# Spreading a 31-tap convolution in other portions over VectorE's program of a two-layer hybrid attention and expert step

**Profiler page.** The page is one execution under the profiler, slowest core; times in us unless marked ns, Lnnn a source line. Parts: engine busy times, 40 slices in busy tenths (PEclk is TensorE's granted clock), DMA queues, the critical chain, the costliest instruction groups (busy, mean ns, idle before and its releaser), DMA issues.

```text
span 1019.3 us, 21067 instructions
## 1 busy us (share of the span) xinstructions
PE 885.9 (87%) x9007; PEld 640.6 (63%) x9009; DVE 420.9 (41%) x920; ACT 339.3 (33%) x766; POOL 166.4 (16%) x170
## 2 busy tenths in 40 slices
PE   5599798967579999999979998999668999998896
PEld 3288556855346766665556973688545676665565
DVE  1348986255123322222145798733543222222214
ACT  2357226141112332322236641533212233232223
POOL 4000200021402222222300002002011122222330
PEclk9699989977789999999997998998788999999999
DMA  9945846653999999999972496575299999999961
GB/s 343 342 153 184 354 166 232 232 210 143 411 370 415 400 382 407 399 411 396 322 219 83 129 351 259 171 256 203 81 367 369 341 376 386 410 400 398 412 226 42
DMA packets 100151, 299.39 MB, mean 294 GB/s; under 512 B 25002, under 2 KB 50300, under 8 KB 83164
## 3 DMA queue, kind: packets, MB, share of 16 engines
q1 hardware_dynamic: 78742, 286.69, 73.8%
q0 software_dynamic: 18784, 9.81, 3.4%
q10 hardware_dynamic: 2534, 1.56, 0.5%
HBM read 384.57 MB, written 1.47 MB: 379 GB/s over the span
## 4 chain that ended last, share of the span: by engine, by line
PE 66%; DVE 13%; DMA 9%; issue 5%; ACT 5%; SPq 1%; POOL 0%; ACTq 0%; DVEq 0%; POOLq 0%
PE bank L1354 17%; PE bank L1388 7%; PE bank L1400 7%; PE bank L1025 6%; PE bank L1257 6%; PE bank L1367 5%; PE bank L1326 5%; DVE acc L1630 4%; DMA ring<-in_moe_w 4%; PE bank L1416 3%; DMA ada<-in_ada_w 2%; PE bank L968 2%; DMA spill<-in_moe_w,row_up 2%; ACT hT L697 1%; DMA ring<-in_w_in 1%
## 5 line engine op out<-in xcount | busy, mean ns | idle before, releaser
L1861 DVE TENSOR_TENSOR hid<-bank,act 128x64 f32<-128x64 f32 x94 | 21.1, 225 | 387.1 <-ACT act L906 387.1
L1354 PE MATMUL bank<-ring,hg 128*32 128x256 f32 x2048 | 134.5, 406 | 42.4 <-issue 39.9
L1354 PEld LDWEIGHTS bank<-ring,hg 128*32 128x32 f32 x2048 | 67.2, 115 | 91.5 <-issue 61.1
L665 POOL DMA_INDIRECT spill<-in_moe_w,row_up x60 | 60.2, 1004 | 344.5 <-PE bank L1354 250.5
L902 ACT ACTIVATE part<-bank 128x256 f32<-128x256 f32 x94 | 36.0, 383 | 230.4 <-PE bank L1354 230.4
L1400 PE MATMUL bank<-sT,yS 128*128 128x256 f32 (+1 forms) x384 | 101.8, 392 | 0.0
L1855 DVE COPY yS<-bank 32x256 f32<-32x256 f32 x188 | 78.0, 415 | 5.8 <-PE bank L1388 2.5
L671 POOL DMA_INDIRECT spill<-in_moe_w,row_down x60 | 59.9, 998 | 110.9 <-PE bank L1388 96.3
L1388 PE MATMUL bank<-ring,hid 128*32 128x256 f32 x1024 | 71.7, 397 | 1.3 <-DVE yS L1855 1.3
L895 ACT ACTIVATE yS<-bank 32x256 f32<-32x256 f32 x188 | 70.7, 376 | 5.7 <-PE bank L1388 2.3
L1400 PEld LDWEIGHTS bank<-sT,yS 128*128 128x128 f32 (+1 forms) x384 | 66.4, 191 | 6.3 <-issue 0.8
(11 more groups left out here) (336 smaller groups left out, 1448.9 us busy)
## 6 DMA issues: line engine op xcount, KB each, us to landing
ring<-in_moe_w SPq DMA_DIRECT2D x192, 1024.0 KB, 9.1
ring<-in_ada_w SPq DMA_DIRECT2D x48, 1024.0 KB, 8.8
ring<-in_w_in SPq DMA_DIRECT2D x14, 1024.0 KB, 8.8
ada<-in_ada_w SPq DMA_DIRECT2D x8, 1024.0 KB, 22.2
ring<-in_w_out SPq DMA_DIRECT2D x8, 1024.0 KB, 7.7
wuq<-in_mla_wuq POOLq DMA_DIRECT2D x2, 768.0 KB, 14.3
ring<-in_w_in SPq DMA_DIRECT2D x2, 640.0 KB, 13.9
wukv<-in_mla_wukv POOLq DMA_DIRECT2D x2, 512.0 KB, 16.0
```

What stands on the lines that cost most here:

```text
L665: pool.indirect_dma_start(spill[:, m, :], None, up_rows[m].rearrange("l e (p k) n -> (l e p) (k n)", k=KT), bass.IndirectOffsetOnAxis(row_ ...
L1354: ins = pe.matmul(B[4][CAP * c:CAP * c + CAP, 0:256], hg[:, buf, k + c % 2, c0:c0 + CAP], w[c // 2][:, (k + c % 2) * 256:(k + c % 2) * 256 ...
```

**Starting point.**

| what | value |
|---|---|
| time, median of 3 runs | 1021.74 us (1019.5 to 1028.68) |
| span of the profiled execution | 1019.3 us |
| TensorE busy | 885.9 us (87%) |
| VectorE busy | 420.9 us (41%) |
| VectorE's share of the chain that ended last | 13% |
| taps' share of that chain (line 1630) | 4% |
| all multiply-adds of line 1630 | 61.8 us in 120, mean 557 ns |

**Reference program.**

```python
def conformer_conv(u, p):
    a, b = jnp.split(u, 2, axis=-1)
    z = a * jax.nn.sigmoid(b)
    z = lax.conv_general_dilated(z, p['conv_w'][:, None, :], window_strides=(1,),
                                 padding=[(CONV_K // 2, CONV_K // 2)],   # CONV_K = 31, CONV_W = 256 channels
                                 dimension_numbers=('NWC', 'WIO', 'NWC'),
                                 feature_group_count=CONV_W) + p['conv_b']
    return jax.nn.silu(layer_norm(z, p['conv_ln_w'], p['conv_ln_b']))
...
    prob = jax.nn.softmax(s.astype(jnp.float32) * scale, axis=-1).astype(v.dtype)   # 8 heads, attention group
...
    mix = jnp.concatenate([o_gla, o_conv, o_mla], axis=-1)
    x = x + g1 * (mix @ p['w_out'])
    x = x + g2 * hier_moe(modulate(x, p['norm2_w'], sh2, sc2), p)
```

**Change tried.** The 31 taps keep their order and their arithmetic. Only the places at which a portion ends are moved. Portions before were 3, 9, 4, 5, 7 and 3 taps, after they are 3, 4, 4, 5, 10 and 5.

```diff
                 taps(0, 3)
                 masked(0)
-                taps(3, 12)
+                taps(3, 7)
                 modulation(1, B[5])
...
-                taps(12, 16)
+                taps(7, 11)
                 masked(1)
...
-                taps(16, 21)
+                taps(11, 16)
...
-                taps(21, 28)
+                taps(16, 26)
                 dve.wait_ge(*exp_done.at(l, 16))
                 link(dve.reciprocal(mx_s[:, 48:64], mx_s[:, 32:48]))
...
-                taps(28, CONV_K)
+                taps(26, CONV_K)
```

**Predicted.** In the mixers' stage the end was taken to pass through VectorE's program order. Per layer, 4.1 us lost against 3.3 gained gave 0.8, 1.6 in all on 1021.7: forecast no change, 1023 us, range 1016 to 1030.

**Outcome.** The edit cost 0.81% of the run time.

| what | before | after |
|---|---|---|
| time, median of 20 runs each | 1021.8 us (1015.9 to 1028.7) | 1030.57 us (1022.1 to 1037.3) |
| ratio, after to before | | 1.0081, 95% interval 1.0055 to 1.0106 |
| span of the profiled execution | 1019.3 us | 1028.8 us |
| mean granted TensorE clock of that execution | 0.932 | 0.921 |
| multiply-adds of line 1630 | 61.8 us, mean 557 ns | 52.8 us, mean 482 ns |

The kernel is slower by 0.81%, some 8 us (8.8 between the medians), although VectorE spends 9 us less in its taps. The first fence is the timeline of the kernel after in its first layer; it answers to the earlier trace rows. (This execution reached the stage 1.44 us later than the one before, for reasons ahead of the change: the reciprocal of line 1609 starts at 104.11 us instead of 102.67.)

A forecast was written before the change was run, and what follows sets the result against it.

The forecast's parts named there:

- The step that failed: Mixers' stage, sum up to the last tap: 4.1 us lost against 3.3 gained, 0.8 us a layer, 1.6 in all.
- the two terms that were weighed: Mixers' stage, per layer: rotary add ending 3.3 us earlier, against the convolution's sum on TensorE coming 4.1 us later.
- the ways to a slower kernel: Strongest one given: rotary products held too, nothing gained in front, full 4.1 us a layer paid, 1030 us.
- the upper bound: Whole kernel: top of the forecast range, 1030 us; slower by over 1% had chance 0.05.
- The gain in front: VectorE at the second modulation: rotary add, held by GpSimd's key copy, ends near 126.96 instead of 130.23 us, gaining 3.3.
- The case for a slower kernel that was given: VectorE's rotary products held one behind the other, no gain in front, 4.1 us a layer lost: 1030 us.
- The price behind: Before the convolution's sum: reciprocal 2.3 us late, two more taps behind the scaling add 1.8, 4.1 us a layer.

**Why the prediction was wrong.**

The forecast was no change, 1023 us (1016 to 1030); the kernel takes 1030.57 us, 0.81% more than before (interval 0.55 to 1.06%).

**Main cause, which the prediction missed: TensorE's clock.** Behind the scaling of the probabilities VectorE runs its last taps, and TensorE's sum for the convolution's layer norm waits for them. The change puts five taps instead of three there. TensorE, which has nothing left to do but wait, is idle 2.65 us instead of 1.31 in the first layer; its granted clock falls from 2.4 to 1.2 GHz, and the sum takes 2.07 us instead of 1.13. In the profiled executions the stretch from the last tap's work to the fifth modulation, TensorE's next long block, grew from 6.07 to 9.06 us in the first layer and from 6.08 to 7.54 in the second: 4.45 of the 7.7 us that the two stages lost there. With that wait filled by eight multiplications of constants, the taps as the change puts them, the kernel took 1023.45 us, 0.9992 of the time before (0.9963 to 1.0021). With the same kind of filling in an earlier gap, in front of the probabilities' transposes, it stayed at 1030.59 us. With the change's two extra taps behind the scaling put into the kernel before, and nothing else, it took 1031.54 us; with those two taken out from behind the scaling and put beside the exponentials, 1024.88 us.

The Trainium skill, in "TensorE: Matmul & The Clock Gate", section "What's actually happening", says that the clock has two states and is set by how busy the engine has lately been. The traces agree: stretches stand at 1.00 or at 0.50, with values between where it changes, and it fell behind idle time.

**The step that failed.** The rotary add, done earlier, was to gain 3.3 us a layer; three more taps beside the exponentials and two more behind the scaling were to delay the convolution's sum by 4.1 us. The step that failed is the sum made of them, "4.1 us are lost against 3.3 gained: 0.8 us a layer". It ends at the last tap and takes what TensorE does behind it as unchanged. The term left out, the slower run of that work, is 2.99 and 1.46 us in the two layers, larger than the net of the two terms that were weighed. Since the clock was missing, it was also missing among the ways to a slower kernel, and the upper bound fell just short. That the change stayed within 1%, as given a chance of 0.9, was luck: nothing in the sum bounded the term left out.

**The gain in front: right.** The prediction let the rotary add wait for GpSimd's key copy and end 3.3 us earlier; it ended 3.45 and 3.47 us earlier. The add took 3.36 us beside the copy instead of 1.22. The case for a slower kernel that was given, that the rotary products are held too, did not come: they took 0.69 us, as before. The Trainium skill, in "SBUF — State Buffer", section "Who interferes with whom", says that a VectorE instruction with two inputs in SBUF contends with a GpSimd instruction that reads SBUF, and one with at most one such input and outside the two-port modes does not. The trace agrees: the add reads two tiles of SBUF, the product one tile of SBUF and one bank.

**The price behind: right for the taps.** 4.1 us a layer were forecast between the rotary add and the last tap; 4.30 and 5.89 us were measured. In the second layer 1.65 of it is the third modulation, the block of TensorE that the rotary add releases: 6.32 us instead of 4.67 at a mean granted clock of 0.59. TensorE had stood idle 3.09 us waiting for the rotary add. That this part is also owed to the change rests on single profiles: the four profiled kernels with the short front show 5.35 to 6.52 us there, the two with the long front 4.62 to 5.49; no run isolates it. Without the third modulation's part (0.08 and 1.65 us) the price is 4.22 and 4.24 us, so the taps' places cost 0.77 us a layer, 1.5 us in all, where 1.6 were forecast.

**What stays open.** The fall does not strike in the same place in each layer or execution: the slow stretch cost 2.99 us in one layer and 1.46 in the other of the same execution. The runs of the kernel after spread over 15 us (those before over nearly 13), and the fastest ones, with a mean clock of 0.926 to 0.930, lie at 1022 to 1026 us. The mean clock alone does not tell short runs from long ones: a run at 0.928 took 1029.39 us, and the kernel with the earlier gap filled had 0.932, as before, in a run of 1030.67. What decides it in one execution was not tried.

The two stages also don't hold all that the medians show. From line 1609, ahead of the taps, to the fifth modulation, both layers together took 136.1 us before and 143.8 after; with the wait in front of the sum filled they took 141.1, so 2.7 us came back there, while the medians came back by 7.1. Between the two stages, where all six programs are alike, the profiled executions took 420.9 to 431.5 us. One profile of each kernel can't tell whether the rest is chance, so the size of the clock's part is less sure than its presence.

**What to carry to other kernels.**

Moving a portion of one engine's work past another engine's wait has two prices: the wait itself, and what the waiting engine does slower afterwards. So when a change lengthens TensorE's idle time in front of work that sets the end, read the granted clock of the stretch before counting that work at its old durations; here 1.2 to 1.3 us more of idle time cost 1.5 to 3 us a layer behind it. If the wait can't be shortened, put it where slow work is hidden, or fill it: eight useless multiplications in each layer gave back 7 us of 1031 here.

**What the runs showed of the hardware.**

In the first layer of the kernel before, a multiply-add of VectorE beside GpSimd's product took 2.48 us and the next one, beside GpSimd's copy, 2.97, instead of 0.48; after the change no tap met either, and line 1630 as a whole became 9 us cheaper (61.8 to 52.8), while the rotary add paid 2.14 us a layer. The hold moved to the next instruction with two inputs in SBUF, and did not go away.

The clock came back while TensorE ran nothing but transposes: in the kernel after, first layer, 160 to 162 us stand at 0.50 and 164 to 166 at 1.00, and between 159.98 and 164.64 us its only work is the 24 transposes of the probabilities.
